# Layer 1's ring of gathered rows: 10 rows for u and 12 for v in place of 8 and 8, and one score block moved two stages earlier

## The chip, the core and the metric

The kernel runs as one program on one core of one Trainium2 chip. The metric is the device time of one execution in microseconds (us); lower is better. The five compute engines have an instruction stream each and run in the order written: PE (matmuls, with weight loads that the profile lists as PEld), DVE (vector), ACT (scalar), POOL (GpSimd, which here issues the indirect gathers) and SP (which issues the plain loads and stores). They meet at semaphores.

## The reference

Two trunk layers over 256 latent and 256 context tokens of 1024 floats: attention, then a retrieval of experts. Layer 1 handles the 256 latent tokens alone. The retrieval, for each token:

```python
s1 = einsum('chd,nd->chn', q[..., :half], keys1); s2 = ...   # 8 heads, 128 + 128 keys
v1, i1 = top_k(s1, 16); v2, i2 = top_k(s2, 16)
sv, si = top_k(all sums v1 + v2, 16)                          # 16 experts per head
idx = e1 * 128 + e2;  g = softmax(sv)
a = gelu(einsum('chkd,cd->chk', u_tab[idx], xc))              # 16 dot products per head
out = einsum('chk,chkd->cd', g * a, v_tab[idx])               # weighted sum of 16 rows
```

So each token takes 8 x 16 rows of 1024 floats from the table u and as many from the table v, both in device memory.

## The kernel before

Tokens lie on the 128 partitions, so layer 1 has two tiles of tokens. A chunk is one tile and one head: 16 gathers of u rows and 16 of v rows, each a DMA_INDIRECT that brings one row of 1024 floats to each of 128 partitions (512 KB). Layer 0 has 32 chunks, layer 1 has 16, numbered 32 to 47; layer 1 thus gathers 512 times. Below, u0, u1, ... and v0, v1, ... count layer 1's gathers from its start, and a quad is four of them.

The rows land in `RING`: u in rows 0 to 7, v in rows 8 to 15. DVE makes a dot product from each u row (`dots`, L693) and counts it in `dotted`; PE multiplies the v rows into `acc` with the weights in `ST` (`vsums`, L1165) and counts each in `vsum`. POOL issues in one fixed order, written by `gather_u` and `gather_v`: for each quad q of a chunk, four u gathers of this chunk and then four v gathers of the chunk before. A gather waits until its row is free: u number n waits for dot n - 8, v number n for `vsum` n - 8. At the end come 16 v gathers without u.

`SCHEDULE` is one list of stages that every engine walks. `gather_stages` writes for layer 1 the stages ("experts", 1, tile, head, quad) and, after the n-th of them (n from 0), the fill items that `fills1` puts at n. Fill items are the rest of the layer's work: `score` (PE computes queries of two heads and their scores, L1365 and L1373; ACT copies them out, L1109 and L1115), `topk` in parts 0, 1, 2 (DVE's selection for two heads), `ixT` and `ixD` (the indices turned for the v gathers). Heads 0 and 1 are chosen ahead of the first chunk. `choose(f, 1, 0, 1, (0, 1, 2, 3, 4))` puts parts 0, 1, 2 of heads 2 and 3 at fills 0, 1, 2. Part 2 has DVE wait for an exponential that ACT makes at the same item (L1119):

```python
op(expand(IE[:, q % 2, :, :], IF[:, :, :], 2))
dve.wait_ge(texp.sem, texp.at(*name))
op(nc.vector.tensor_reduce(out=SM[:, :], in_=SV[:, :, :], axis=AX.X, op=ALU.add))   # L952
```

After a chunk's fourth quad stands `weights`: ACT's Gelu (L1124), DVE's product (L978, L714), PE's spread of it (L1397) and ACT's copy to `ST` (L1126).

The query weights come through `WR`, three slots of 1 MB each (L582, on SP's queue). A slot is loaded again once the last query matmul that reads it is done. The layer's last score block, heads 6 and 7, has two halves; the second takes the slot of the block before (heads 4 and 5), so SP issues it when that block's queries are done. After heads 6 and 7 nothing uses `WR`.

Of the kernel before, what the change touches and what calls it, by code (L numbers as in the profile page):

```python
# [23 lines left out]
P = 128  # L24
D = 1024
# [12 lines left out]
PH = 8  # L38
TOPK = 16
NKEYS = 128  # L40
NEXP = NKEYS * NKEYS
NU = NV = 8
PAIR = 2 * TOPK


# [177 lines left out]
def fills1():  # L223
    lat = (0, 1)
    f = {}
    put(f, 0, ("ixT", 1, 0, 0), ("score", 1, lat, (4, 5)))
    put(f, 1, ("ixD", 1, 0, 0))
    put(f, 4, ("score", 1, lat, (6, 7)))
    put(f, 7, ("bc", 1, LAT, G2))
    choose(f, 1, 0, 1, (0, 1, 2, 3, 4))  # L230
    choose(f, 1, 0, 2, (8, 9, 10, 11, 12))
    choose(f, 1, 0, 3, (14, 15, 16, 17, 18))
    choose(f, 1, 1, 0, (20, 21, 22, 23, 24))
    choose(f, 1, 1, 1, (26, 27, 28, 29, 30))
# [123 lines left out]
def program(nc, t):  # L358
# [3 lines left out]
    with es:  # L362
# [10 lines left out]
        BC = sb("BC", [P, 5, D])  # L373
        SCR = sb("SCR", [P, 4096])
        WR = sb("WR", [P, WSLOTS, KC // 2, CW])
        RING = sb("RING", [P, NU + NV, D])
        U, V = RING[:, 0:NU, :], RING[:, NU:NU + NV, :]
        G1B, G2B = BC[:, 0, :], (BC[:, 3, :], BC[:, 4, :])
        BCF = BC[:, 0:3, :].rearrange("p a b -> p (a b)")

# [96 lines left out]
        texp = Count(sem("texp"), topks)  # L477
        chosen = Count(sem("chosen"), topks)
        scores_used = Count(sem("scores_used"), topks)
        u_in = [sem(f"u_in{i}") for i in range(NU)]  # L480
        v_in = [sem(f"v_in{i}") for i in range(NV)]
        dotted, gelud, weighted, vsum, updated = (sem(n) for n in ("dotted", "gelud", "weighted", "vsum", "updated"))
        dch, ach = sem("dch"), sem("ach")
        stored = sem("stored")
# [107 lines left out]
        @block.gpsimd  # L592
        def _(pool):
            nc.gpsimd.memset(ident[:, :], 0.0).then_inc(consts, 1)
            nc.gpsimd.memset(MK[:, :, :], 0.0).then_inc(consts, 1)
            pool.wait_ge(consts, 2)
            nc.gpsimd.affine_select(out=ident[:, :], in_=ident[:, :], compare_op=ALU.not_equal, fill=1.0,
                                    base=0, pattern=[[-1, P]], channel_multiplier=1).then_inc(consts, 1)

            nc.gpsimd.affine_select(out=MK[:, 0, :], in_=MK[:, 0, :], compare_op=ALU.is_ge, fill=MASKED,  # L600
                                    base=0, pattern=[[-1, P]], channel_multiplier=1).then_inc(consts, 1)

            nc.gpsimd.affine_select(out=MK[:, 1, :], in_=MK[:, 1, :], compare_op=ALU.is_ge, fill=MASKED,
                                    base=0, pattern=[[1, P]], channel_multiplier=-1).then_inc(consts, 1)
            nc.gpsimd.iota(IOI[:, :], pattern=[[1, NCAND]], base=0, channel_multiplier=0).then_inc(consts, 1)
            tables = {"u": t["p_u"].rearrange("l n d -> (l n) d"), "v": t["p_v"].rearrange("l n d -> (l n) d")}

            def gather(table, ring, n, rows, slot_in):
                pool.indirect_dma_start(out=ring[:, n % NU, :], out_offset=None, in_=tables[table],  # L609
                                        in_offset=bass.IndirectOffsetOnAxis(ap=rows, axis=0)).then_inc(slot_in[n % NU], 16)  # L610

            def gather_u(c, s):
                if c > 0 or s >= NU:
                    pool.wait_ge(dotted, c * TOPK + s - NU + 1)
                col = (c % PH) * TOPK + s
                gather("u", U, s, IDX[:, (c // PH) % 2, col:col + 1], u_in)

            def gather_v(c, s):
                if c > 0 or s >= NV:
                    pool.wait_ge(vsum, c * TOPK + s - NV + 1)  # L620
                col = (c % PH) * TOPK + s
                gather("v", V, s, IDV[:, (c // PH) % 2, col:col + 1], v_in)

            def turned(l, c):
                tile, h = ORDER[l][(c - 32 * l) // PH], c % PH
                pool.wait_ge(*evac(("ixT", l, tile, h // 2)))

            for s in SCHEDULE:
                if s[0] == "experts":
                    _, l, tile, h, q = s  # L630
                    c = chunk0(l, tile) + h
                    if q == 0:
                        pool.wait_ge(chosen.sem, chosen.at("topk", l, tile, h // 2))
                        if c > 32 * l:
                            turned(l, c - 1)
                    for s_ in range(4 * q, 4 * q + 4):
                        gather_u(c, s_)
                    if c > 32 * l:
                        for s_ in range(4 * q, 4 * q + 4):
                            gather_v(c - 1, s_)  # L640
                elif s[0] == "experts_end":
                    l = s[1]
                    c = chunk0(l, ORDER[l][-1]) + PH - 1
                    turned(l, c)
                    for s_ in range(TOPK):
                        gather_v(c, s_)


        @block.vector
        def _(dve):  # L650
# [35 lines left out]
                            op(nc.vector.match_replace(out=rows, in_to_replace=vals[:, 0:8], in_values=rows, imm_value=LOWEST))  # L686
                        after()

            def dots(c, q):

                for s in range(4 * q, 4 * q + 4):
                    dve.wait_ge(u_in[s % NU], 16 * (2 * c + s // NU + 1))
                    nc.vector.scalar_tensor_tensor(out=U[:, s % NU, :], in0=U[:, s % NU, :], scalar=1.0,  # L693
                                                   in1=acc[:, 1, :], op0=ALU.mult, op1=ALU.mult,
                                                   accum_out=A[:, c % 2, s:s + 1]).then_inc(dotted, 1)
                last[0] = (dotted, c * TOPK + 4 * q + 4)
# [29 lines left out]
            for s in SCHEDULE:  # L726
# [233 lines left out]
                elif kind == "ixD":  # L960
                    _, l, tile, q = s
                    name = ("ixT", l, tile, q)
                    ready(name)
                    taken(nc.vector.tensor_copy(IDV[:, chunk0(l, tile) // PH % 2, 2 * q * TOPK:2 * (q + 1) * TOPK],
                                                bank(name)[:, 0:2 * TOPK]), name)
                elif kind == "experts":
                    _, l, tile, h, q = s
                    after()
                    if (h, q) == (0, 0):
                        ready(("xin", l, tile))  # L970
                    dots(chunk0(l, tile) + h, q)
# [158 lines left out]
        def _(pe):  # L1130
# [19 lines left out]
            def tr(out, in_, k=P):  # L1150
                return nc.tensor.transpose(out, in_, ident[0:k, 0:k])  # L1151

            def vsums(c, q):

                n, h = c // PH, c % PH
                if q == 0:
                    pe.wait_ge(*evac(("wT", c)))
                if (h, q) == (0, 0) and n > 0:
                    pe.wait_ge(updated, 2 * n)
                for s in range(4 * q, 4 * q + 4):  # L1160
                    pe.wait_ge(v_in[s % NV], 16 * (2 * c + s // NV + 1))
                for hf in range(2):
                    for g in range(4):
                        s = 4 * q + g
                        ins = nc.tensor.matmul(acc[32 * g:32 * g + 32, 0, hf * 512:hf * 512 + 512], ST[:, c % 2, s, :],  # L1165
                                               V[:, s % NV, hf * 512:hf * 512 + 512],
                                               start=((h, q) == (0, 0)), stop=((h, q) == (PH - 1, 3)))
                        if hf == 1:
                            ins.then_inc(vsum, 1)
# [1 line left out]
            for s in SCHEDULE:  # L1171
# [226 lines left out]
                elif kind == "experts":  # L1398
                    _, l, tile, h, q = s
                    c = chunk0(l, tile) + h  # L1400
                    if c > 32 * l:
                        vsums(c - 1, q)
                elif kind == "experts_end":
                    c = chunk0(s[1], ORDER[s[1]][-1]) + PH - 1
                    for q in range(4):
                        vsums(c, q)


# [47 lines left out]
```

## Time and profile before

| what | us |
|---|---|
| median of 3 runs (2594.03 to 2603.54) | 2597.66 |
| profiled execution, its own time | 2605.83 |
| its span, first to last instruction | 2604.0 |
| PE, DVE, POOL, ACT busy | 1429.6, 1535.9, 1487.9, 335.6 |
| mean GB/s over the span | 357 |

Times of rows count from the span's start. The gathers of layer 1 begin at 1901.74 us. A timeline row gives start, duration, engine, line, operation, and in brackets how long the engine was idle before it and what ended that. A window row gives its length, the busy time and count of PE, PEld, DVE, ACT and POOL, PE's granted clock (1.00 is full), the DMA engines' busy share and GB/s.

### The profile page before, as it was taken

How to read it: one execution, taken by the hardware profiler on the slowest of the kernel's cores; microseconds unless marked ns; L12 is line 12 of the kernel's file. 1: busy time of each engine (PE TensorE's matmuls, PEld its weight loads, DVE VectorE, ACT ScalarE, POOL GpSimd, SP SyncE). 2: the span in 40 equal slices, each digit the busy share in tenths (PEclk: the TensorE clock that was granted, in tenths of full speed). 3: DMA queues.
4: the chain of work that ended last, by engine and by line, in shares of the span. 5: the costliest groups of instructions: out<-in, count | busy, mean ns of one | idle time of the engine just before them, and what ended most of it. 6: DMA issues, size and time to landing. Idle time of an engine off the chain costs nothing.

```text
span 2604.0 us, 21455 instructions
## 1 busy us (share of the span) xinstructions
PE 1429.6 (55%) x6942; PEld 631.5 (24%) x6942; DVE 1535.9 (59%) x3968; ACT 335.6 (13%) x660; POOL 1487.9 (57%) x1546
## 2 busy tenths in 40 slices
PE   7896763556666654455344533359865433443343
PEld 3456420123314431112101201027553000100000
DVE  1327769769755566555665655417186776487452
ACT  2321111122201100010101000015111000000000
POOL 0003667776766575655677677610047777777773
PEclk9998786677788876667555766679877566556655
DMA  9716999999999999999999999951279999999996
GB/s 349 258 49 247 407 405 409 409 409 360 391 406 407 406 400 405 404 405 403 407 408 409 404 405 409 383 178 34 87 284 399 409 409 409 409 407 406 410 410 259
DMA packets 282573, 928.49 MB, mean 357 GB/s; under 512 B 27600, under 2 KB 28384, under 8 KB 282208
## 3 DMA queue, kind: packets, MB, share of 16 engines
q0 software_dynamic: 221184, 805.40, 78.3%
q1 hardware_dynamic: 61280, 121.73, 12.7%
q8 instruction: 57, 0.93, 0.1%
q14 instruction: 52, 0.43, 0.0%
HBM read 925.98 MB, written 1.05 MB: 356 GB/s over the span
## 4 chain that ended last, share of the span: by engine, by line
DMA 31%; PE 24%; POOL 23%; DVE 10%; issue 10%; ACT 2%; SPq 0%; POOLq 0%; DVEq 0%; ACTq 0%
POOL RING L609 23%; DMA RING<-in_p_v,IDV 22%; DMA RING<-in_p_u,IDX 9%; PE acc L1165 7%; PE wk L1227 4%; PE wk L1365 4%; DVE RING L693 3%; PE wk L1350 3%; PE wk L1151 1%; PE wk L1194 1%; DVE TI L682 1%; PE wk L1309 1%; PE acc L1267 1%; DVE TV L679 1%; ACT HT L1021 1%
## 5 line engine op out<-in xcount | busy, mean ns | idle before, releaser
L693 DVE SCALAR_TENSOR_TENSOR RING<-RING,acc 128x1024 f32<-128x1024 f32 x768 | 920.3, 1219 | 572.8 <-DMA RING<-in_p_u,IDX 526.0
L1165 PE MATMUL acc<-RING,ST 128*32 128x512 f32 x3072 | 627.7, 960 | 996.4 <-DMA RING<-in_p_v,IDV 993.7
L609 POOL DMA_INDIRECT RING<-in_p_u,IDX x768 | 739.3, 963 | 670.1 <-DVE WG L957 402.9
L609 POOL DMA_INDIRECT RING<-in_p_v,IDV x768 | 747.0, 973 | 428.2 <-PE acc L1165 221.9
L1165 PEld LDWEIGHTS acc<-RING,ST 128*32 128x32 f32 x3072 | 121.8, 148 | 1396.5 <-issue 1382.2
L1365 PE MATMUL wk<-HT,WR 128*128 128x256 f32 x768 | 185.1, 406 | 27.4 <-DMA WR<-in_p_w_q 25.4
L1365 PEld LDWEIGHTS wk<-HT,WR 128*128 128x128 f32 x768 | 156.9, 206 | 61.5 <-issue 35.1
L1227 PE MATMUL wk<-WR,HT 128*128 128x512 f32 x256 | 116.5, 612 | 6.1 <-DMA WR<-in_o_w_in 3.9
L1124 ACT ACTIVATE GA<-A 128x16 f32<-128x16 f32 x48 | 10.3, 215 | 709.9 <-DVE RING L693 709.8
L1397 PE MATMUL wk<-SELW,WE 128*128 128x512 f32 x96 | 77.5, 900 | 38.0 <-DVE WE L714 38.0
L1126 ACT ACTIVATE ST<-wk 128x512 f32<-128x512 f32 x48 | 28.7, 597 | 391.8 <-PE wk L1397 391.8
L679 DVE MAX8 TV<-SCR 128x8 f32<-128x128 f32 x192 | 41.9, 281 | 52.8 <-ACT SCR L1115 51.2
L1227 PEld LDWEIGHTS wk<-WR,HT 128*128 128x128 f32 x256 | 49.5, 196 | 70.8 <-issue 63.3
L693 DVE DVE_READ_ACCUMULATOR RING<-RING,acc 128x1 f32 x768 | 63.2, 82 | 0.0
L707 DVE TENSOR_TENSOR acc<-acc,BC 128x1024 f32<-128x1024 f32 x6 | 7.4, 1232 | 93.5 <-PE acc L1165 93.5
L1151 PE MATMUL wk<-ident,SCR 128*128 128x128 f32 x272 | 42.6, 300 | 30.9 <-DVE SCR L884 25.8
L682 DVE FIND_INDEX8 TI<-TV,SCR 128x8 uint32<-128x128 f32 x192 | 51.2, 285 | 0.0
L978 DVE TENSOR_TENSOR WT<-GA,WG 128x16 f32<-128x16 f32 x48 | 8.4, 176 | 72.4 <-ACT GA L1124 72.4
L901 DVE TENSOR_TENSOR wk<-wk,BC 128x512 f32<-128x512 f32 x12 | 7.8, 694 | 70.7 <-PE wk L1350 70.7
L860 DVE TENSOR_REDUCE STM<-acc 128x2 f32<-128x1024 f32 (+1 forms) x28 | 27.9, 996 | 34.9 <-PE acc L1273 22.8
L1397 PEld LDWEIGHTS wk<-SELW,WE 128*128 128x128 f32 x96 | 21.4, 279 | 110.2 <-issue 63.1
L1109 ACT ACTIVATE QS<-wk 128x512 f32<-128x512 f32 x24 | 14.3, 597 | 254.3 <-PE wk L1365 254.3
(177 smaller groups left out, 1526.4 us busy)
## 6 DMA issues: line engine op xcount, KB each, us to landing
WR<-in_ada_w SPq DMA_DIRECT2D x31, 1024.0 KB, 13.2
WR<-in_p_w_q SPq DMA_DIRECT2D x24, 1024.0 KB, 9.0
RING<-in_ada_w SPq DMA_DIRECT2D x17, 1024.0 KB, 13.7
WR<-in_o_w_in SPq DMA_DIRECT2D x14, 1024.0 KB, 14.0
RING<-in_p_u,IDX POOLq DMA_INDIRECT x768, 12.3
RING<-in_p_v,IDV POOLq DMA_INDIRECT x768, 11.8
WR<-in_e_w_in SPq DMA_DIRECT2D x8, 1024.0 KB, 15.2
WR<-in_e_w_out SPq DMA_DIRECT2D x7, 1024.0 KB, 13.4
```

What stands on the lines that cost most here:

```text
L609: pool.indirect_dma_start(out=ring[:, n % NU, :], out_offset=None, in_=tables[table], in_offset=bass.IndirectOffsetOnAxis(ap=rows, axis=0) ...
L679: op(nc.vector.max(out=vals[:, h:h + 8], in_=rows))
L682: op(nc.vector.max_index(out=idxs[:, h:h + 8], in_max=vals[:, h:h + 8], in_values=rows))
L693: nc.vector.scalar_tensor_tensor(out=U[:, s % NU, :], in0=U[:, s % NU, :], scalar=1.0, in1=acc[:, 1, :], op0=ALU.mult, op1=ALU.mult, accum ...
L860: op(nc.vector.tensor_reduce(out=m[:, 0, :], in_=att_scores(name), axis=AX.X, op=ALU.max))
L1126: taken(nc.scalar.activation(ST[:, c % 2, :, :].rearrange("p s n -> p (s n)"), bank(("wT", c)), ACT.Copy), ("wT", c))
L1151: return nc.tensor.transpose(out, in_, ident[0:k, 0:k])
L1165: ins = nc.tensor.matmul(acc[32 * g:32 * g + 32, 0, hf * 512:hf * 512 + 512], ST[:, c % 2, s, :], V[:, s % NV, hf * 512:hf * 512 + 512], s ...
L1227: ins = nc.tensor.matmul(bank(s, a), HT[:, 4 * jh + jj, tile * P:tile * P + P], w[:, jj, :], start=(jh == 0 and jj == 0), stop=(jh == 1 an ...
L1350: ins = nc.tensor.matmul(bank(s, a), YT[l][tile][:, 4 * jh + jj, :], w[:, jj, :], start=(jh == 0 and jj == 0), stop=(jh == 1 and jj == 3))
L1365: ins = nc.tensor.matmul(o[:, half * n:half * n + n], w[j // 4][:, j % 4, cols], HT[:, j, tiles[0] * P:tiles[0] * P + n], start=(j == 0), ...
L1397: done(nc.tensor.matmul(o, WE[:, c % 2, :], SELW[:, :, :].rearrange("p s n -> p (s n)"), start=True, stop=True))
```

## The change

Layer 1's u ring becomes `RING` rows 0 to 9 and its v ring `RING` rows 10 to 15 with six rows made of the three `WR` slots (16 to 21). u number n then waits for dot n - 10, v number n for `vsum` n - 12. The first use of a `WR` row (v6 to v11) waits until the last query matmul of heads 6 and 7 is done. The first use of each other row in layer 1 waits for all dots and sums of layer 0. The score block of heads 6 and 7 moves from fill 4 to fill 2; as it is put before `choose` is called, it stands in fill 2 ahead of topk part 2 of heads 2 and 3. Semaphores of arrival are now one per row. Layer 0's rings keep 8 and 8.

```diff
-NU = NV = 8
+NROWS = 16
+URING = (tuple(range(8)), tuple(range(10)))
+VRING = (tuple(range(8, 16)), tuple(range(10, 22)))
...
-    put(f, 4, ("score", 1, lat, (6, 7)))
+    put(f, 2, ("score", 1, lat, (6, 7)))
...
+def ring_row(rings, l, n):
+
+    r = rings[l][n % len(rings[l])]
+    before = sum(len(range(k[m].index(r), gathers(m), len(k[m]))) for m in range(l) for k in (URING, VRING) if r in k[m])
+    return r, before + n // len(rings[l]) + 1
...
+        WROWS = WR[:, :, :, :].rearrange("p s k n -> p (s k n)").rearrange("p (r d) -> p r d", d=D)
...
+            def gather(table, rings, l, n, rows):
+                r, _ = ring_row(rings, l, n)
+                if r >= NROWS and n < len(rings[l]):
+                    pool.wait_ge(*made(("score", 1, (0, 1), (6, 7), "Q", 7)))
+                pool.indirect_dma_start(out=row(r), out_offset=None, in_=tables[table],
+                                        in_offset=bass.IndirectOffsetOnAxis(ap=rows, axis=0)).then_inc(row_in[r], 16)
+
+            def gather_u(l, c, s):
+                n = (c - 32 * l) * TOPK + s
+                if n >= len(URING[l]):
+                    pool.wait_ge(dotted, c * TOPK + s - len(URING[l]) + 1)
+                elif l > 0:
+                    pool.wait_ge(dotted, 32 * l * TOPK)
+                    pool.wait_ge(vsum, 32 * l * TOPK)
...
+            def gather_v(l, c, s):
+                n = (c - 32 * l) * TOPK + s
+                if n >= len(VRING[l]):
+                    pool.wait_ge(vsum, c * TOPK + s - len(VRING[l]) + 1)
```

`dots` and `vsums` take their row and its count from `ring_row` in the same way.

## Rows read from the trace of the kernel before

**Rows 1.** The page: GB/s moved in 40 equal slices of the span

```profile
GB/s 349 258 49 247 407 405 409 409 409 360 391 406 407 406 400 405 404 405 403 407 408 409 404 405 409 383 178 34 87 284 399 409 409 409 409 407 406 410 410 259
```

**Rows 2.** Windows of layer 1's gathers: middle, tail, start

```profile
1995.00:2550.00 555.00, 221.94 (x922) 48.68 (x914) 362.00 (x892) 28.91 (x46) 415.75 (x433) 0.58 1.03 409
...
2555.00:2592.00 37.00, 18.46 (x86) 3.66 (x82) 5.36 (x10) 2.10 (x3) 14.98 (x16) 0.64 0.74 264
...
1902.00:1928.00 26.00, 15.96 (x70) 13.81 (x70) 16.58 (x67) 2.39 (x4) 14.85 (x16) 0.74 0.94 351
1928.00:1948.00 20.00, 7.25 (x39) 6.32 (x39) 19.17 (x46) 3.41 (x6) 12.21 (x13) 0.77 0.88 329
...
1948.00:1963.00 15.00, 14.51 (x59) 9.53 (x58) 8.80 (x17) 1.19 (x2) 11.34 (x13) 0.74 1.02 410
1963.00:1990.00 27.00, 17.99 (x110) 10.81 (x109) 14.70 (x25) 3.76 (x7) 17.11 (x19) 0.87 1.00 383
```

**Rows 3.** Two windows of 2 us around the first stop

```profile
1932.00:1934.00 2.00, 2.00 (x17) 1.92 (x16) 2.00 (x5) 0.94 (x2) 1.15 (x2) 1.00 0.15 34
...
1938.00:1940.00 2.00, 0.00 (x0) 0.00 (x0) 1.97 (x2) 0.00 (x0) 1.55 (x1) 0.69 0.94 326
```

**Rows 4.** Timeline of POOL at the start: u0, u12, u13, u16, v12

```profile
1901.74 0.94 POOL L609 DMA_INDIRECT RING<-in_p_u,IDX  x1 [186.54 <-DVE WG L957]
...
1923.20 0.93 POOL L609 DMA_INDIRECT RING<-in_p_u,IDX  x1 [5.98 <-DVE RING L693]
1924.43 0.93 POOL L609 DMA_INDIRECT RING<-in_p_u,IDX  x1 [0.30 <-DVE RING L693]
...
1932.54 0.94 POOL L609 DMA_INDIRECT RING<-in_p_u,IDX  x1 [4.43 <-DVE RING L693]
...
1972.98 0.93 POOL L609 DMA_INDIRECT RING<-in_p_v,IDV  x1 [4.71 <-PE acc L1165]
```

**Rows 5.** Timeline of DVE: dot 11, part 2 behind the exponential, dot 12

```profile
1933.94 1.21 DVE L693 SCALAR_TENSOR_TENSOR RING<-RING,acc 128x1024 f32<-128x1024 f32 x1
...
1941.12 0.18 DVE L952 TENSOR_REDUCE SM<-SV 128x2 f32<-128x32 f32 x1
...
1941.84 1.22 DVE L693 SCALAR_TENSOR_TENSOR RING<-RING,acc 128x1024 f32<-128x1024 f32 x1
```

**Rows 6.** Timeline of PE: queries of heads 4, 5 and of 6, 7

```profile
1915.75 16.98 PE L1365 MATMUL wk<-HT,WR 128*128 128x256 f32 x64 [10.04 <-DMA WR<-in_p_w_q]
...
1954.13 14.89 PE L1365 MATMUL wk<-HT,WR 128*128 128x256 f32 x64
```

**Rows 7.** Timeline of ACT: the exponential, behind the copies of heads 4, 5

```profile
1935.10 0.22 ACT L1119 ACTIVATE SV<-SV 128x32 f32<-128x32 f32 x1
```

**Rows 8.** SP's loads: L582 landing, 1852 to 1900

```profile
DMA to landing us min/median/max: 5.1/5.1/5.1
```

**Rows 9.** The same of 1900 to 1904, and the issue at 1932.76

```profile
DMA to landing us min/median/max: 12.0/12.0/12.0
...
1932.76 0.37 SPq L582 DMA_DIRECT2D WR<-in_p_w_q  x1
```

**Rows 10.** Timeline of POOL in the tail: last chunk's v quads 0, 1, 3

```profile
2558.84 0.94 POOL L609 DMA_INDIRECT RING<-in_p_v,IDV  x1 [6.08 <-PE acc L1165]
...
2568.40 0.94 POOL L609 DMA_INDIRECT RING<-in_p_v,IDV  x1 [4.89 <-PE acc L1165]
...
2582.26 0.94 POOL L609 DMA_INDIRECT RING<-in_p_v,IDV  x1 [4.24 <-PE acc L1165]
```

**Rows 11.** Timeline of PE in the tail

```profile
2554.47 3.64 PE L1165 MATMUL acc<-RING,ST 128*32 128x512 f32 x16 [6.60 <-DMA RING<-in_p_v,IDV]
...
2570.86 1.92 PE L1165 MATMUL acc<-RING,ST 128*32 128x512 f32 x16 [0.69 <-ACT ST L1126]
...
2591.50 3.64 PE L1165 MATMUL acc<-RING,ST 128*32 128x512 f32 x16 [4.41 <-DMA RING<-in_p_v,IDV]
```

**Rows 12.** Timeline of DVE: the last dot

```profile
2559.40 1.22 DVE L693 SCALAR_TENSOR_TENSOR RING<-RING,acc 128x1024 f32<-128x1024 f32 x1
```

More of the change, by code:

```diff
@@ L252, in chunk0, with gathers @@
     return 32 * l + PH * ORDER[l].index(t)
+def gathers(l):
+    return TOPK * PH * len(ORDER[l])
+def ring_row(rings, l, n):
+    r = rings[l][n % len(rings[l])]
+    before = sum(len(range(k[m].index(r), gathers(m), len(k[m]))) for m in range(l) for k in (URING, VRING) if r in k[m])
+    return r, before + n // len(rings[l]) + 1
 def work_order():
@@ L375, in program @@
         WR = sb("WR", [P, WSLOTS, KC // 2, CW])
-        RING = sb("RING", [P, NU + NV, D])
-        U, V = RING[:, 0:NU, :], RING[:, NU:NU + NV, :]
+        RING = sb("RING", [P, NROWS, D])
+        WROWS = WR[:, :, :, :].rearrange("p s k n -> p (s k n)").rearrange("p (r d) -> p r d", d=D)
         G1B, G2B = BC[:, 0, :], (BC[:, 3, :], BC[:, 4, :])
@@ L479, in program @@
         scores_used = Count(sem("scores_used"), topks)
-        u_in = [sem(f"u_in{i}") for i in range(NU)]
-        v_in = [sem(f"v_in{i}") for i in range(NV)]
+        row_in = [sem(f"row_in{i}") for i in range(max(r for ring in URING + VRING for r in ring) + 1)]
         dotted, gelud, weighted, vsum, updated = (sem(n) for n in ("dotted", "gelud", "weighted", "vsum", "updated"))
@@ L518, in slot_rows, with row @@
             return RING[:, r:r + 2, :].rearrange("p a b -> p (a b)").rearrange("p (k n) -> p k n", k=KC // 2)
+        def row(r):
+            return RING[:, r, :] if r < NROWS else WROWS[:, r - NROWS, :]
         def block_used(name):
@@ L606, in _ @@
             tables = {"u": t["p_u"].rearrange("l n d -> (l n) d"), "v": t["p_v"].rearrange("l n d -> (l n) d")}
[L608 to L614, printed above, removed]
-                col = (c % PH) * TOPK + s
[L616 to L620, printed above, removed]
+            def gather(table, rings, l, n, rows):
[11 more added lines that the diff above has]
+                    pool.wait_ge(vsum, 32 * l * TOPK)
+                col = (c % PH) * TOPK + s
+                gather("u", URING, l, n, IDX[:, (c // PH) % 2, col:col + 1])
+            def gather_v(l, c, s):
+                n = (c - 32 * l) * TOPK + s
+                if n >= len(VRING[l]):
+                    pool.wait_ge(vsum, c * TOPK + s - len(VRING[l]) + 1)
                 col = (c % PH) * TOPK + s
-                gather("v", V, s, IDV[:, (c // PH) % 2, col:col + 1], v_in)
+                gather("v", VRING, l, n, IDV[:, (c // PH) % 2, col:col + 1])
             def turned(l, c):
@@ L636, in _ @@
                     for s_ in range(4 * q, 4 * q + 4):
-                        gather_u(c, s_)
+                        gather_u(l, c, s_)
                     if c > 32 * l:
                         for s_ in range(4 * q, 4 * q + 4):
-                            gather_v(c - 1, s_)
+                            gather_v(l, c - 1, s_)
                 elif s[0] == "experts_end":
@@ L645, in _ @@
                     for s_ in range(TOPK):
-                        gather_v(c, s_)
+                        gather_v(l, c, s_)
         @block.vector
@@ L687, in topk16, with dots @@
                         after()
-            def dots(c, q):
+            def dots(l, c, q):
                 for s in range(4 * q, 4 * q + 4):
-                    dve.wait_ge(u_in[s % NU], 16 * (2 * c + s // NU + 1))
-                    nc.vector.scalar_tensor_tensor(out=U[:, s % NU, :], in0=U[:, s % NU, :], scalar=1.0,
+                    r, uses = ring_row(URING, l, (c - 32 * l) * TOPK + s)
+                    dve.wait_ge(row_in[r], 16 * uses)
+                    nc.vector.scalar_tensor_tensor(out=row(r), in0=row(r), scalar=1.0,
                                                    in1=acc[:, 1, :], op0=ALU.mult, op1=ALU.mult,
@@ L970, in _ @@
                         ready(("xin", l, tile))
-                    dots(chunk0(l, tile) + h, q)
+                    dots(l, chunk0(l, tile) + h, q)
                     if tile != ORDER[l][0] and (h, q) == (0, 3):
@@ L1151, in tr, with vsums @@
                 return nc.tensor.transpose(out, in_, ident[0:k, 0:k])
-            def vsums(c, q):
+            def vsums(l, c, q):
                 n, h = c // PH, c % PH
+                rows = [ring_row(VRING, l, (c - 32 * l) * TOPK + s) for s in range(4 * q, 4 * q + 4)]
                 if q == 0:
@@ L1159, in vsums @@
                     pe.wait_ge(updated, 2 * n)
-                for s in range(4 * q, 4 * q + 4):
-                    pe.wait_ge(v_in[s % NV], 16 * (2 * c + s // NV + 1))
+                for r, uses in rows:
+                    pe.wait_ge(row_in[r], 16 * uses)
                 for hf in range(2):
@@ L1165, in vsums @@
                         ins = nc.tensor.matmul(acc[32 * g:32 * g + 32, 0, hf * 512:hf * 512 + 512], ST[:, c % 2, s, :],
-                                               V[:, s % NV, hf * 512:hf * 512 + 512],
+                                               row(rows[g][0])[:, hf * 512:hf * 512 + 512],
                                                start=((h, q) == (0, 0)), stop=((h, q) == (PH - 1, 3)))
@@ L1401, in _ @@
                     if c > 32 * l:
-                        vsums(c - 1, q)
+                        vsums(l, c - 1, q)
                 elif kind == "experts_end":
@@ L1405, in _ @@
                     for q in range(4):
-                        vsums(c, q)
+                        vsums(s[1], c, q)
 INPUTS = ["x", "c", "ctx", "c_ctx", "ada_w", "ada_b", "norm1_g", "norm2_g", "final_g", "e_w_in", "e_q_norm_g",
```

## The prediction, made before the changed kernel ran

> **What bounds the kernel now.** I read the page's slices first. From slice 31 to slice 39 the core moves 406 to 410 GB/s, and the same figure stands in most of layer 0's gathers [rows 1]. One window over the middle of layer 1 says it sharper: 555 us at 409 GB/s, DMA share 1.03, with PE busy 222 and DVE 362 of the 555 [rows 2]. So the gathers are bound by what the DMA engines move. One gather is 524,288 bytes, hence 1.28 us at 409 GB/s, and 512 of them are 656 us. POOL needs 1.24 us for each (1923.20 to 1924.43) [rows 4], just less. A deeper ring can't make those 656 us shorter; it can only fill the time in which the DMA engines have nothing to do. That time I take from the windows, as length x (1 - rate/409) [rows 2]:
>
> - 1902 to 1928: 3.7 us, mostly the start of the first gather.
> - 1928 to 1948: 3.9 us. u16 waits for dot 8, behind DVE's topk; POOL idles 4.43 us and between 1932 and 1934 only 34 GB/s flow [rows 3, 4].
> - 1963 to 1990: 1.7 us. v12 waits for quad 1's sums, which PE makes only after the queries of heads 6 and 7 (1954.13 + 14.89); POOL idles 4.71 us [rows 4, 6].
> - 2555 to 2592: 13.1 us, the tail.
>
> All that the two new depths can win is these last three, 18.7 us or 0.7%. Then I read the timelines of POOL, DVE, PE, ACT and SP for both ends, since each wait there must be placed again.
>
> **u's two more rows, at the start.** u12 waited for dot 4 and POOL idled 5.98 us [rows 4]; now u12 and u13 wait for dots 2 and 3, done before, and leave near 1916.6. u16 and u17 wait for dots 6 and 7 and leave near 1927. Up to 1928 the queue had been given 16 gathers and two weight loads (8.39 + 2.10 = 10.49 MB) and had moved 26 x 351 GB/s = 9.13 MB [rows 2], so it ran dry 1.36 MB or 3.3 us later, at 1931.3. Two more gathers carry it 2.6 us further, to 1933.9. Flow began again about 1934.3 in the old trace, 1.8 us after u16's issue at 1932.54 [rows 3, 4]; u18 leaves at that time now. The first stop is closed but for 0.4 us.
>
> **The score block in fill 2.** This is the part with a price. Its second weight half is issued at 1932.76, when the queries of heads 4 and 5 are done [rows 9]; that doesn't move. PE starts when it has landed. A load alone takes 5.1 us [rows 8]; the one issued near 1903.5, two loads beside gathers, took 12.0 [rows 9]. Ends: 1937.9 and 1944.8. One load whose bytes share the engines evenly with gathers is 2.1 MB, 5.1 us from 1934.3, thus 1939.4; I take 1940.0.
>
> The Trainium skill says the same of the sharing (DMA: Bandwidth & Descriptors, section "Queues, rings and completion order"): each engine takes turns between the queues that have work, a packet at a time. Without turns, with the load served first, it would land at 1937.9 and the sum below would be 2.1 us lower; no row of the old trace has a lone load among gathers.
>
> From PE's start to the end of the exponential: in the block before, 1915.75 to 1935.32, that is 19.6 us, with queries of 16.98 us that began at the lower clock [rows 6, 7]. PE has been idle since 1934.6 and the granted clock fell between 1938 and 1940 (0.69) [rows 3], so I take 19.6 and not 2 us less. ACT walks the same list: the copies of heads 6 and 7 stand ahead of the exponential of heads 2 and 3. It ends at 1940.0 + 19.6 = 1959.6, and was at 1935.32 before [rows 7].
>
> DVE comes to its wait for it at 1941.1 [rows 5] and stands for 18.5 us. Queued behind it: the rest of part 2, dot 12, and with dot 12 everything POOL wants next. From L952 to the end of dot 12 are 1.94 us (1941.12 to 1943.06) [rows 5]: 1961.6. In POOL's order stand u18, u19, v0 to v3, u20, u21 (dot 11 ended at 1935.15 [rows 5]), then u22, which waits for dot 12: issue at 1961.9, flow at 1963.7. The wait for the `WR` rows stands two gathers further (v6) and asks for queries that end near 1957; it costs nothing, being covered by this one.
>
> When does the queue run dry? Given by then: 26 gathers (13.63 MB), three loads (3.15) and the final gain (0.52), 17.30 MB. By 1934.3, 11.54 MB are through; the other 5.76 take 14.1 us: 1948.4. The DMA engines then stand still for 15.3 us.
>
> The bill at 1963.7: before, 9.13 + 6.58 + 6.15 + 0.28 = 22.14 MB had moved by then (three windows and 0.7 us) [rows 2]; now 17.30. The lack, 4.84 MB, is 11.8 us. The restart adds part of what the first start lost (3.7 us less some 1.7 of pure delay; ends 0 and 2), I take 1.0. The old 1.7 us of 1963 to 1990 go away: v12 is the first v that waits for a sum, and POOL comes to it 18 gathers after 1961.9, near 1984, when quad 0's sums (possible from about 1970) are long done. Start: 11.8 + 1.0 - 1.7 = +11.1 us.
>
> DVE is then 18 us late, but a chunk of gathers takes 41 us and DVE some 20 us of dots and at most 17 of topk, so it catches up behind the landings. PE's later work only moves into idle time.
>
> **The middle** stays at 409 GB/s: nothing. Layer 0 has the same rings: nothing. The two added waits on layer 0's counts are met long before 1901.74: nothing.
>
> **The tail.** Before, the last 16 v gathers are let go by PE's sums: v quads 0, 1 and 3 of the last chunk found POOL idle 6.08, 4.89 and 4.24 us, each for the sums two quads back [rows 10, 11]. With 12 rows each waits for the sums three back. Call L the landing of the last u quad (2559.3 before: last dot at 2559.40 [rows 12]). At 1.28 us a gather, 20 v gathers follow it. v quad 2 waits for the sums of the chunk before's quad 3: L + 5.1 + 3.7 = L + 8.8, flow at L + 10.7, wanted at L + 15.4. The last quad waits for sums of quad 0, behind the weights: L + 5.1 + 3.7 + 2.1 + 0.7 + 3.7 + 0.1 = L + 15.4, flow at L + 17.2, wanted at L + 20.5. None is late, the nearest by 3 us. So of 13.1 us there stay the run-out of the last gathers and the 0.6 us to the window's end, some 2.6; the tail gives back 10.5 us (ends 0 and 12). Behind the last landing nothing changes: last sums at 2591.50, end of span 12.5 us later.
>
> **Sum.** +11.1 - 10.5 = +0.6 us on the profiled execution's own time, 2605.83 to 2606.4. It lies 8.2 us above the median of the runs, so the median goes from 2597.66 to about 2598.3. The two ends nearly cancel: no change that a measurement tells apart, which for this kernel is 0.5%, or 13 us, either way.
>
> **Rivals.**
>
> - The exponential doesn't hold DVE (ACT gets to it first, or DVE's lateness is covered). Then POOL runs on to v6 near 1948.3 and waits there for the queries' end near 1957; flow at 1958.8 with 30 gathers given. Before, 20.13 MB had moved by then, now 19.40: 1.8 us behind, + 1.0 - 1.7 = +1.1, and -10.5 in the tail: -9.4, 2588.3. For it: the old trace shows no such hold. Against: ACT's order is written out in the list. 12 in 100.
> - The other side: the tail gives nothing back. Place: the last four v quads. If the last quad waits 3 us longer than I count, gains begin to shrink; below 11.1 us given back in the tail the kernel is slower than before, with nothing it stands at +11.1, 2608.8. For it: L + 15.4 is a long chain through Gelu, DVE, PE and ACT. 15 in 100.
> - PE's clock stays low through the queries of heads 6 and 7. The old 16.98 against 14.89 means some 4 us of low clock; all low would be 29.8, 12.8 us more, and each goes straight into the stop: 2611.1. Against: the block before got the full clock within its stretch. 4 in 100.
> - Neither end stops at all, all but the first 3.7 us filled: -16, 2582. It would need the queries' weights sooner; 4 in 100.
>
> **Numbers.** My forecast has 65 in 100; by the load's ends (-2.1, +4.8), the restart (1 either way) and the runs' own spread its range is 2593 to 2604. For 8 in 10 it must reach the first two rivals: 2587 to 2609. Faster by over 0.5% (below 2584.7): 5 in 100, the last rival and a little. Slower by over 0.5% (above 2610.6): 8 in 100, the third rival and a tail that fails with a late load. Within 0.5%: 87.
>
> **What would show it.** Queries of heads 6 and 7 on PE from about 1940. DVE idle some 18 us ahead of the reduce of part 2, released by ACT's exponential. One POOL idle of some 19 us ending near 1962, released by a dot, and after v6 none by PE. GB/s near zero from 1948 to 1963, and full from 1928 to 1948. In the last 45 us full rate until about 5 us before the last landing, POOL released by PE with little idle. I am wrong if DVE isn't held, if the queue is not dry at 1949, or if the tail's rate still has holes.

## The result: slower by a third of a per cent, just past the forecast range

| kernel | median of the runs, us | lowest to highest |
|---|---|---|
| before | 2600.70 (12 runs) | 2594.03 to 2605.03 |
| changed | 2609.88 (12 runs) | 2605.76 to 2612.12 |

The ratio is 1.0034, 95% interval 1.0026 to 1.0043: 9.2 us slower, inside the 0.5% that I had named as no change, but clear of zero at this number of runs and 0.9 us past my upper end of 2609. A second timing gave 1.0028 (1.0019 to 1.0038), 7.3 us. The profiled execution took 2608.21 us, its span 2606.3.

The page's slices of the changed kernel; counted from 1, slices 30 and 31 hold the start of layer 1's gathers (they answer to [rows 1]):

```profile
GB/s 349 257 49 251 405 406 408 409 409 370 394 406 407 405 403 405 404 405 403 404 409 409 405 401 409 377 162 34 97 266 354 409 409 409 409 410 409 410 410 302
```

Windows of the changed kernel (columns as in [rows 2]):

```profile
1928.00:1948.00 20.00, 10.80 (x48) 9.21 (x47) 8.75 (x10) 1.63 (x4) 8.97 (x8) 0.74 0.86 338
1948.00:1963.00 15.00, 8.65 (x48) 7.66 (x46) 5.28 (x12) 3.87 (x7) 2.73 (x3) 0.89 0.11 29
1963.00:1990.00 27.00, 12.45 (x54) 3.37 (x54) 20.15 (x37) 0.88 (x3) 20.29 (x23) 0.56 1.00 385
...
1995.00:2550.00 555.00, 217.18 (x932) 48.86 (x924) 366.08 (x920) 31.98 (x50) 421.24 (x439) 0.62 1.03 409
2555.00:2592.00 37.00, 17.92 (x94) 3.52 (x86) 10.22 (x18) 2.10 (x3) 14.97 (x16) 0.74 0.94 362
```

The middle is the same 409 GB/s. The window from 1948 to 1963, which moved 410 GB/s before [rows 2], now moves 29. The window from 2555 moves 362 in place of 264, but the two can't be compared as they stand: the last dot now comes 9.6 us later, so this window opens 14 us ahead of it and not 4.4. From 1963 to 1990 the one loses 1.7 us and the other 1.6: before by v12's stop, now by the restart. POOL of the changed kernel, where it stood idle near the start (u0, u14, u16, u18, u22), answers to [rows 4]:

```profile
1899.07 0.94 POOL L629 DMA_INDIRECT RING<-in_p_u,IDX  x1 [186.71 <-DVE WG L983]
...
1918.84 0.94 POOL L629 DMA_INDIRECT RING<-in_p_u,IDX  x1 [2.69 <-DVE RING L719]
...
1922.86 0.94 POOL L629 DMA_INDIRECT RING<-in_p_u,IDX  x1 [1.84 <-DVE IDV L990]
...
1927.70 0.94 POOL L629 DMA_INDIRECT RING<-in_p_u,IDX  x1 [2.67 <-DVE RING L719]
...
1959.66 0.94 POOL L629 DMA_INDIRECT RING<-in_p_u,IDX  x1 [20.55 <-DVE RING L719]
```

One stop of 20.55 us ahead of u22, released by a dot. What held DVE, read backwards through its timeline, ACT's, PE's and SP's (they answer to [rows 5 to 7] and [rows 9]):

```profile
1957.43 0.19 DVE L978 TENSOR_REDUCE SM<-SV 128x2 f32<-128x32 f32 x1 [20.55 <-ACT SV L1145]
1958.16 1.22 DVE L719 SCALAR_TENSOR_TENSOR RING<-RING,acc 128x1024 f32<-128x1024 f32 x1
```

```profile
1954.84 0.60 ACT L1135 ACTIVATE QS<-wk 128x512 f32<-128x512 f32 x1 [6.31 <-PE wk L1392]
...
1956.68 0.60 ACT L1141 ACTIVATE SCR<-wk 128x512 f32<-128x512 f32 x1 [0.36 <-PE wk L1400]
1957.18 0.22 ACT L1145 ACTIVATE SV<-SV 128x32 f32<-128x32 f32 x1
```

```profile
1938.78 16.02 PE L1392 MATMUL wk<-HT,WR 128*128 128x256 f32 x64 [9.20 <-DMA WR<-in_p_w_q]
```

```profile
1927.76 0.37 SPq L599 DMA_DIRECT2D WR<-in_p_w_q  x1
```

A load issued at 1927.76 lets PE start at 1938.78; the copies of heads 6 and 7 end near 1957.2; only then does ACT make the exponential of heads 2 and 3, whose input had been ready since 1926; DVE wakes 20.55 us late. The tail, POOL, DVE and PE (answers to [rows 10 to 12]):

```profile
2558.10 0.94 POOL L629 DMA_INDIRECT RING<-in_p_v,IDV  x1 [4.50 <-PE acc L1192]
...
2567.84 0.94 POOL L629 DMA_INDIRECT RING<-in_p_v,IDV  x1 [5.08 <-PE acc L1192]
...
2578.08 0.94 POOL L629 DMA_INDIRECT WR<-in_p_v,IDV  x1 [5.58 <-PE acc L1192]
```

```profile
2569.00 1.22 DVE L719 SCALAR_TENSOR_TENSOR RING<-RING,acc 128x1024 f32<-128x1024 f32 x1
```

```profile
2584.26 0.89 PE L1192 MATMUL acc<-RING,ST 128*32 128x512 f32 x2 [2.76 <-DMA WR<-in_p_v,IDV]
...
2594.26 3.24 PE L1192 MATMUL acc<-RING,ST 128*32 128x512 f32 x16 [3.07 <-DMA RING<-in_p_v,IDV]
```

POOL still idles there, 4.5 to 5.6 us, where I had expected little; but the sums of the last v quads start 5.0 us apart to the end (2584.26, 2589.27, 2594.26), which is the pace of four gathers. The last sums begin 25.3 us after the last dot, and 32.1 us after it before [rows 11, 12].

### The profile page after: what moved, and what is told of

Same layout as the page of the kernel before. It is cut to its first block, busy times and chain, and to the rows that moved or that the text cites. A ratio compares the mean times of both kernels' runs of the same rounds, so it can differ in the third digit from the quotient of the medians.

```text
span 2606.3 us, 21464 instructions
## 1 busy us (share of the span) xinstructions
PE 1416.4 (54%) x6942; PEld 630.3 (24%) x6942; DVE 1535.5 (59%) x3968; ACT 335.5 (13%) x660; POOL 1486.1 (57%) x1546
## 4 chain that ended last, share of the span: by engine, by line
DMA 32%; PE 25%; POOL 24%; issue 9%; DVE 8%; ACT 2%; SPq 1%; POOLq 0%; DVEq 0%; ACTq 0%
DMA RING<-in_p_v,IDV 22%; POOL RING L629 20%; PE acc L1192 7%; DMA RING<-in_p_u,IDX 7%; PE wk L1392 6%; PE wk L1254 4%; POOL WR L629 3%; PE wk L1377 3%; DVE RING L719 3%; DMA WR<-in_p_v,IDV 1%; PE wk L1177 1%; DMA WR<-in_p_w_q 1%; PE wk L1336 1%; PE acc L1294 1%; PE wk L1221 1%
## 5 line engine op out<-in xcount | busy, mean ns | idle before, releaser
L1192 PE MATMUL acc<-RING,ST 128*32 128x512 f32 x2568 | 546.4, 936 | 884.1 <-DMA RING<-in_p_v,IDV 757.4
L629 POOL DMA_INDIRECT RING<-in_p_v,IDV x642 | 619.6, 965 | 370.9 <-PE acc L1192 199.6
L1192 PEld LDWEIGHTS acc<-RING,ST 128*32 128x32 f32 x2568 | 106.3, 146 | 1229.6 <-issue 1217.5
L1192 PE MATMUL acc<-WR,ST 128*32 128x512 f32 x504 | 146.9, 1025 | 127.3 <-DMA WR<-in_p_v,IDV 127.3
L629 POOL DMA_INDIRECT WR<-in_p_v,IDV x126 | 120.2, 954 | 43.7 <-issue 36.0
L1424 PE MATMUL wk<-SELW,WE 128*128 128x512 f32 x96 | 71.1, 831 | 35.0 <-DVE WE L740 35.0
L1152 ACT ACTIVATE ST<-wk 128x512 f32<-128x512 f32 x48 | 28.7, 597 | 382.5 <-PE wk L1424 382.5
L1192 PEld LDWEIGHTS acc<-WR,ST 128*32 128x32 f32 x504 | 25.5, 155 | 176.6 <-issue 176.6
## 6 DMA issues: line engine op xcount, KB each, us to landing
WR<-in_ada_w SPq DMA_DIRECT2D x31, 1024.0 KB, 12.3
RING<-in_p_u,IDX POOLq DMA_INDIRECT x768, 12.8
```

Of the source, the lines that this page charges most:

```text
L629: pool.indirect_dma_start(out=row(r), out_offset=None, in_=tables[table], in_offset=bass.IndirectOffsetOnAxis(ap=rows, axis=0)).then_inc(r ...
L1152: taken(nc.scalar.activation(ST[:, c % 2, :, :].rearrange("p s n -> p (s n)"), bank(("wT", c)), ACT.Copy), ("wT", c))
L1424: done(nc.tensor.matmul(o, WE[:, c % 2, :], SELW[:, :, :].rearrange("p s n -> p (s n)"), start=True, stop=True))
```

## The experiments

Layer 1 from its first gather on can be cut in three at points that every profile shows: first gather to last dot, last dot to the start of the last sums, and these to the end of the span. All profiles of this study, with the time against before from the timed runs:

| kernel | first gather at | to last dot | to last sums | to end | sum, us | ratio (95%) |
|---|---|---|---|---|---|---|
| before | 1901.74 | 657.7 | 32.1 | 12.5 | 702.3 | |
| before, second profile | 1898.14 | 655.5 | 33.4 | 12.3 | 701.3 | |
| before, third profile | 1899.80 | 655.6 | 33.0 | 12.4 | 701.0 | |
| changed | 1899.07 | 669.9 | 25.3 | 12.0 | 707.2 | 1.0034 (1.0026 to 1.0043) |
| changed, second profile | 1894.86 | 674.5 | 25.3 | 12.1 | 711.8 | 1.0028 (1.0019 to 1.0038) |
| move alone | 1898.64 | 669.2 | 32.8 | 12.5 | 714.6 | 1.0053 (1.0039 to 1.0067) |
| rings alone | 1899.00 | 669.3 | 25.3 | 12.4 | 707.1 | 1.0026 (1.0017 to 1.0035) |
| block behind part 2 | 1896.21 | 664.7 | 25.3 | 10.7 | 700.7 | 0.9999 (0.9990 to 1.0007) |
| block at fill 3 | 1893.49 | 665.3 | 25.3 | 10.7 | 701.3 | 1.0016 (1.0007 to 1.0025) |
| 12 late v rows | 1900.09 | 655.0 | 25.3 | 10.7 | 691.0 | 0.9967 (0.9956 to 0.9978) |
| 14 late v rows | 1903.16 | 655.7 | 25.3 | 10.7 | 691.6 | 0.9962 (0.9949 to 0.9974) |
| and u in v's rows | 1899.85 | 653.4 | 25.3 | 12.4 | 691.2 | 0.9967 (0.9954 to 0.9980) |
| and part 2 later | 1898.62 | 652.5 | 25.3 | 12.5 | 690.2 | 0.9949 (0.9935 to 0.9962) |

**The move alone.** The kernel before with

```diff
-    put(f, 4, ("score", 1, lat, (6, 7)))
+    put(f, 2, ("score", 1, lat, (6, 7)))
```

> The kernel before with the score block of heads 6 and 7 at fill 2 and the rings left at 8 and 8. Theory A (the exponential of heads 2 and 3 stands behind that block's copies on ScalarE and holds VectorE, and with it dot 12): VectorE idle near 20 us ahead of the reduce in topk part 2, POOL stopped until dot 12 has ended, and with nothing won in the tail +12 to +15 us on the median of before. Rival (the hold is harmless, the changed kernel's loss is the wait for the weight slots or the slots themselves): within 3 us of before.

2615.02 us, +0.53%, 13 to 14 us and inside my 12 to 15. DVE, then POOL:

```profile
1953.48 0.19 DVE L952 TENSOR_REDUCE SM<-SV 128x2 f32<-128x32 f32 x1 [14.81 <-ACT SV L1119]
```

```profile
1955.71 0.94 POOL L609 DMA_INDIRECT RING<-in_p_u,IDX  x1 [14.82 <-DVE RING L693]
```

With the rings untouched the same hold appears (14.81 us; I had said near 20), stops POOL for the same 14.82 us and costs 13.0 us to the last dot against before's mean of 656.2. The hold and its price are shown; no ring row is needed for them. Why it is shorter here than in the changed kernel is told below, with the load.

**The rings alone.** The changed kernel with the block back at fill 4, the reverse of the diff above.

> The changed kernel with the score block back at fill 4. VectorE isn't held, but v6 needs a weight slot and waits for queries that end near 1969 us instead of 1955. Theory A (each of the two waits by itself stops the gathers for about as long): POOL idle some 20 us ahead of v6, released by PE, DMA dry for about 17 us, and +5 to +8 us on before. Rival (only the move costs, the rings bring their gain as soon as it is undone): 5 to 9 us faster than before.

2607.19 us, +0.26%, which is 5 to 7 us, as I had said, and no gain:

```profile
1964.21 0.94 POOL L629 DMA_INDIRECT WR<-in_p_v,IDV  x1 [19.31 <-PE wk L1392]
```

v6 finds its weight slot in use and POOL stands 19.31 us for PE's queries. So both parts of the change stop the gathers once, by two different waits, for about as long; together they don't add, since the later wait is over when the earlier ends.

**The block behind part 2.** The changed kernel with

```diff
-    put(f, 2, ("score", 1, lat, (6, 7)))
...
     choose(f, 1, 0, 1, (0, 1, 2, 3, 4))
+    put(f, 2, ("score", 1, lat, (6, 7)))
```

> The changed kernel with the score block still at fill 2 but listed behind topk part 2, so that the exponential comes first on ScalarE. VectorE then does dots 12 to 15 and is held later, by the Gelu of the first chunk, which now stands behind the copies. Theory A: POOL gets as far as v5 and waits for the queries (near 1955); 4 more gathers are out, the dry stretch shrinks from 17 us to about 7: 8 to 11 us faster than the changed kernel, within 3 us of before. Rival (the exponential's place doesn't matter): as the changed kernel, +9.

2601.07 us, the time of before, and 0.29 to 0.35% less than the changed kernel in its two timings:

```profile
1959.28 0.18 DVE L1004 TENSOR_TENSOR WT<-GA,WG 128x16 f32<-128x16 f32 x1 [19.49 <-ACT GA L1150]
```

```profile
1955.52 0.94 POOL L629 DMA_INDIRECT WR<-in_p_v,IDV  x1 [13.84 <-PE wk L1392]
```

The order of two items in one list is worth 7.5 to 9 us. DVE is still held 19.49 us, now by the Gelu, but four dots are done by then and POOL gets as far as v6. The dry stretch shrinks less than I had said (about 7 us): the 15 us from 1945 on move 126 GB/s, which is 10.4 us missing.

**The block at fill 3.** As the changed kernel, with `put(f, 3, ...)`.

> The changed kernel with the score block at fill 3, behind the first chunk's weights: neither the exponential nor the Gelu is held, PE spreads the weights first and the queries end near 1964. Theory A (the wait of v6 for the slots alone is left): POOL idle some 15 us ahead of v6, DMA dry about 11 us, -1 to +3 us against before. Rival (without a hold of VectorE there is no loss at the start): 6 to 9 us faster than before.

2606.23 us, +0.16% (0.07 to 0.25), 4 us; I had said -1 to +3.

```profile
1954.23 0.94 POOL L629 DMA_INDIRECT WR<-in_p_v,IDV  x1 [15.65 <-PE wk L1392]
```

DVE has no hold left (0.28 us ahead of the weights), and a stop of 15.65 us by the slots alone remains. Its profiled execution, 2596.7, is the fastest of its runs, so the 701.3 of the table flatters it.

**Late rows, 12 and 14.** Block at fill 4, u in rows 0 to 7 as before, v in rows 8 to 15 up to v11, and then in a longer ring. Each gather now waits for the last reader of its row, from a plan that is written out ahead:

```diff
+def row_of(l, kind, n):
+    if kind == "u":
+        return n % 8
+    if l == 0 or n < 12:
+        return 8 + n % 8
+    return (16, 17, 18, 19, 12, 13, 14, 15, 8, 9, 10, 11)[(n - 12) % 12]
```

and for 14 `(16, 17, 18, 19, 20, 21, 12, 13, 14, 15, 8, 9, 10, 11)[(n - 12) % 14]`.

> Score block at fill 4 as before, u in rows 0 to 7, v in rows 8 to 15 for its first twelve gathers and from v12 on in 12 rows, four of them weight slots (the first of those is free at about the time that POOL comes to it). So the start is that of before and only the tail is deeper. Theory A (the tail gives back 6 to 7 us, read from the landings: last u landing to last v landing 25.2 us in the changed kernel, 32.1 before): 6 to 8 us faster than before. Rival of the prediction (10.5 us, read from the bytes): 10 to 12 faster. Rival (the weight slots as rows cost something of their own): same or slower than before.

> As the kernel with 12 late v rows, but with all six slot rows, 14 in all. Theory A (the tail is bound by the landings already at 12): within 1.5 us of it. Rival (each further row of lead buys more tail): 2 us or more faster than it.

2592.67 and 2591.19 us, -0.33% and -0.38%, against before's 2601.34; these are 8.6 and 9.9 us. With 12:

```profile
1967.15 0.94 POOL L653 DMA_INDIRECT WR<-in_p_v,IDV  x1 [1.47 <-PE wk L1407]
```

```profile
2555.10 1.22 DVE L734 SCALAR_TENSOR_TENSOR RING<-RING,acc 128x1024 f32<-128x1024 f32 x1
```

```profile
2580.37 1.92 PE L1207 MATMUL acc<-WR,ST 128*32 128x512 f32 x16 [1.48 <-DMA WR<-in_p_v,IDV]
```

Taken in at v12 the slots make POOL wait 1.47 us. The tail is 25.3 us with 12 rows as with 14, so 12 are enough. The timed 8.6 us lie between my 6 to 8 by the landings and my 10 to 12 by the bytes, and their interval (5.7 to 11.4) can't tell these apart. The rows can: of the 10.5 us between this profile and the mean of before's three (691.0 against 701.5), 7.6 lie between the last dot and the last sums, 1.7 behind these and 1.2 ahead of the last dot. The weight slots as rows cost nothing that these runs show.

**u8 to u11 in v's rows.** As 14 late rows, with

```diff
     if kind == "u":
-        return n % 8
+        return (0, 1, 2, 3, 4, 5, 6, 7, 12, 13, 14, 15)[n] if l == 1 and n < 12 else (n - 12 * l) % 8
```

> As the kernel with 14 late v rows, and u8 to u11 lie in the rows that v4 to v7 take afterwards, so that u16 waits for dot 4 instead of dot 8. Theory A (the first stop of before, 3.9 us missing between 1928 and 1948, is filled): 2.5 to 4 us faster than 14 late rows, in all 9 to 12 us faster than before. Rival (the fill only moves the stop to u20, which still waits for dot 12): as 14 late rows.

2591.98 us, the time of 14 late rows: the rival, within what these runs tell apart. Windows of it:

```profile
1926.00:1930.00 4.00, 4.00 (x20) 3.51 (x20) 3.76 (x21) 0.00 (x0) 2.87 (x4) 1.00 1.03 410
1930.00:1934.00 4.00, 2.81 (x21) 2.52 (x19) 3.96 (x7) 2.33 (x5) 2.99 (x4) 1.00 1.03 411
...
1942.00:1946.00 4.00, 0.72 (x1) 0.50 (x2) 3.65 (x9) 0.21 (x1) 3.09 (x4) 0.50 0.96 351
1946.00:1950.00 4.00, 3.98 (x18) 1.69 (x20) 4.00 (x9) 0.60 (x1) 2.84 (x4) 0.50 0.95 334
```

```profile
1941.29 0.94 POOL L653 DMA_INDIRECT RING<-in_p_u,IDX  x1 [5.50 <-DVE RING L734]
```

The hole before 1934 is filled, and part of it comes back behind a stop of 5.50 us ahead of u20, which waits for dot 12, behind topk part 2. The profile has 2.3 us less to the last dot than with 14 late rows (653.4 for 655.7), and 1.7 us more behind the last sums.

**Part 2 later.** The kernel just told, with

```diff
-    choose(f, 1, 0, 1, (0, 1, 2, 3, 4))
+    choose(f, 1, 0, 1, (0, 1, 3, 6, 7))
```

> The kernel with 14 late v rows and u8 to u11 in the rows of v4 to v7, and topk part 2 of heads 2 and 3 moved from fill 2 to fill 3, behind dots 12 to 15 (its ixT and ixD to fills 6 and 7). Theory A (VectorE's order decides when u20 may start: dot 12 then ends some 6 us sooner): no POOL idle ahead of u20 (5.5 us in the kernel before this step), DMA rate whole from 1942 to 1954, 1.5 to 3 us faster than that kernel, 10 to 13 us faster than before. Rival (the stop only moves on to the next u that waits for a dot behind part 2): the same time as that kernel.

2588.54 us, -0.51% (0.38 to 0.65): 13 us faster than before and 20 us faster than the changed kernel (2608.85 in its second timing, taken beside this one).

```profile
1942.00:1954.00 12.00, 9.89 (x42) 6.18 (x43) 11.11 (x22) 0.00 (x0) 9.16 (x10) 0.70 1.03 409
```

The stop ahead of u20 is gone and these 12 us run full, so that DVE's order set it is shown. What it is worth is not: I had said 1.5 to 3 us less than the kernel before this step, the profiles differ by 1.0 us, and the two ratios by 4.7 us with intervals that overlap.

**Both kernels profiled again.**

> The kernel before, profiled a second time: how much of a difference between two profiles is not the kernel's. From the first gather of layer 1 to the end of the span the first profile has 702.3 us (2604.0 - 1901.74) and the changed kernel 707.2 (2606.3 - 1899.07), which is 4.9 us, while the medians differ by 9.2. Theory A (the missing 4 us are chance of the profiled executions): 698 to 703 us here. Theory B (they lie ahead of layer 1's gathers, where the changed kernel would then be slower in general): 702 to 703 again.

> The kernel before, a third profile: 701 to 703 us from the first gather of layer 1 to the end, whatever the time of its first gather.

> The changed kernel once more, timed anew and profiled a second time. Its first timing gave 9.2 us over before, while from layer 1's first gather on the profiles of the two kernels differ by only 5 to 6 us (707.2 against 702.3 and 701.3). Theory A (the rest is chance between timings): a ratio near 1.0025, and 706 to 708 us from the first gather on. Theory B (some 3 us more lie ahead of layer 1 in every execution): a ratio of 1.0034 again, and a first gather later than before's 1898 to 1902 us.

Before repeats: 701.3 and 701.0 us from the first gather. The changed kernel doesn't: 711.8 after 707.2. Its ratio is theory A's, its 711.8 us are not; against theory B, its first gather comes at 1894.86 and so no later than before's. Its stop and what set it, POOL, DVE, SP and PE:

```profile
1959.33 0.94 POOL L629 DMA_INDIRECT RING<-in_p_u,IDX  x1 [23.69 <-DVE RING L719]
```

```profile
1957.10 0.19 DVE L978 TENSOR_REDUCE SM<-SV 128x2 f32<-128x32 f32 x1 [23.69 <-ACT SV L1145]
```

```profile
1926.09 0.37 SPq L599 DMA_DIRECT2D WR<-in_p_w_q  x1
```

```profile
1938.88 15.58 PE L1392 MATMUL wk<-HT,WR 128*128 128x256 f32 x64 [10.98 <-DMA WR<-in_p_w_q]
```

The hold is 23.69 us this time. Two things make it longer: the load was issued 31.2 us after the first gather in place of 28.7, and it took 12.8 us to PE's start in place of 11.0. What I had put down to chance of the profiles is the length of the hold itself. The mean of the two, 709.5, less before's 701.5 is 8.0 us, between the two timed differences (9.2 and 7.3); as far as two profiles can tell, nothing is left for layer 0.

## Why the prediction was wrong

Against the means of three and two profiles (656.25, 32.84, 12.42 before; 672.21, 25.27, 12.06 changed), my sum reads:

| term | predicted | measured |
|---|---|---|
| to the last dot | +11.1 | +16.0 |
| last dot to last sums | -10.5 | -7.6 |
| to the end | 0 | -0.4 |
| sum | +0.6 | +8.0 |

**The mechanism held.** DVE held by an exponential behind the block's copies, POOL stopped for dot 12 ahead of u22, v6's wait covered, the first stop nearly closed (410 GB/s from 1925 to 1930 in the first profile of the changed kernel), the middle untouched, the tail's landings at full pace: each is in the trace, and the two single undoings gave the times that follow from it. One of my signs of being wrong did come: the tail's rate still has holes. Two terms of the sum were mis-sized, both to the same side.

**"I take 1940.0" was the first.** From the load's issue to PE's start I took 7.2 us; 11.0 and 12.8 were measured, close to my upper end of 12.0. I had let the load's bytes flow from 1934.3, when the old kernel's queue started again after its first stop. But the change closes that stop, so the load meets a queue that is full. The block behind part 2, which has the deeper u ring too, took 12.0 us (issue at 1927.18, PE's start at 1939.17). The move alone keeps the old ring and its first stop, and there the load, issued at 1927.30, took 7.5 us; POOL, then PE:

```profile
1930.02 0.93 POOL L609 DMA_INDIRECT RING<-in_p_u,IDX  x1 [4.43 <-DVE RING L693]
```

```profile
1934.78 16.08 PE L1365 MATMUL wk<-HT,WR 128*128 128x256 f32 x64 [5.66 <-DMA WR<-in_p_w_q]
```

So my 7.2 us was right for one part of the change and wrong for the two together. It rests on one profile of the move alone against three with the deeper ring. It also explains the shorter hold of the move alone: of the 5.7 us between 14.81 and 20.55, the load is 3.5, and for the other 2.2 DVE came later to its wait.

In the first profile an earlier issue hid the slow load: the block before ended 28.7 us after the first gather in place of 31.0, and u22 left 60.6 us after it where I had 60.2. In the second it left after 64.5. On the rule of turns that the prediction cites: a load served first would land in about 5 us, and that is excluded; but even turns in bytes, which I had read into it, fit only the 7.5 us beside the partly idle queue (286 to 362 GB/s in the windows of 2 us from 1926 to 1936). The restart was also slower, 310 GB/s over 8 us (1.9 us lost, 1.0 taken), and the queue ran dry about 45.7 us after the first gather, 1.0 us sooner than counted. The windows of the changed kernel's two profiles, first and second:

```profile
1944.00:1962.00 18.00, 12.65 (x67) 11.16 (x65) 4.47 (x11) 3.79 (x6) 1.87 (x2) 0.94 0.09 23
1962.00:1970.00 8.00, 6.33 (x22) 2.20 (x22) 7.62 (x16) 0.81 (x2) 6.03 (x7) 0.50 0.90 310
```

```profile
1925.00:1930.00 5.00, 2.90 (x21) 2.58 (x20) 4.93 (x8) 1.79 (x3) 4.09 (x4) 1.00 0.86 323
...
1936.00:1944.00 8.00, 5.12 (x17) 4.30 (x18) 0.00 (x0) 0.00 (x0) 0.00 (x0) 0.63 0.79 313
1944.00:1962.00 18.00, 12.31 (x65) 10.88 (x63) 4.80 (x11) 3.79 (x6) 2.06 (x3) 0.92 0.05 10
```

By length x (1 - rate/409) the stop is 17.0 us in the first and 19.4 (1.9 and 17.6, rounded) in the second; I had 15.3. In the first profile the longer stop and the slower restart are all that parts its +13.7 us to the last dot from my +11.1. In the second a dip ahead of the stop (323 GB/s from 1925 to 1930) takes another 1.1 us.

**"The tail gives back 10.5 us" was the second.** I had followed the landings (last dot + 25.6 us to the last of them, 25.3 measured) and then priced the tail by bytes: of 13.1 us missing, 2.6 were to stay. Before, the last dot stood 32.1 us ahead of the last sums, which prices the tail at 6.5 us from rows that were in my text; all profiles together make it 7.6. By bytes more stays than I had said. The first of these windows of the changed kernel lies around its last dot as 2555 to 2592 lay before, the second reaches from the last dot to the last sums:

```profile
2564.60:2601.60 37.00, 18.21 (x98) 3.75 (x90) 9.02 (x14) 2.24 (x4) 11.23 (x12) 0.78 0.68 258
2569.00:2594.30 25.30, 12.02 (x70) 2.69 (x72) 1.69 (x4) 2.10 (x3) 10.29 (x11) 0.80 0.82 307
```

The first moves 9.5 MB, 23.3 us at 409 GB/s, and its bytes have ended by 2594.8, 30.2 us after its start: 6.9 us stay missing where I had 2.6. The second moves 7.8 MB, the bytes of 15 gathers, while 20 of them land; some 5 were through before the last dot. So the landings can keep full pace while the rate has holes. In the changed kernel the quad that POOL issued from 2567.84 on counts as landed at 2584.26, with nothing else issued until 2578.08; but the rate falls away from 2576 on, so its bytes, all but some 0.14 MB, were through by 2578:

```profile
2574.00:2576.00 2.00, 1.77 (x12) 0.54 (x16) 0.00 (x0) 0.00 (x0) 0.00 (x0) 0.50 1.04 414
2576.00:2578.00 2.00, 2.00 (x13) 0.38 (x6) 0.00 (x0) 0.00 (x0) 0.00 (x0) 0.59 0.65 258
2578.00:2580.00 2.00, 1.31 (x6) 0.21 (x9) 0.00 (x0) 1.06 (x2) 1.62 (x2) 1.00 0.29 70
```

With the load at my own upper end (+4.8) and the tail at 6.5 us my sum would have been 11.1 + 4.8 - 6.5 = +9.4 us, 0.36%.

**The rivals.** That the exponential doesn't hold DVE is excluded by the two DVE rows and by the 7.5 to 9 us that its place in the list is worth. That the tail gives nothing back is excluded by 25.3 against 32.8. The clock came up within the queries (granted clock 0.50 from 1940 to 1942, 1.00 from 1944 on; 16.02 us in all). That neither end stops is excluded by the stop of 20.55 us. None of them is what happened: the result lies on the side of the second, by sizes and not by its mechanism.

**The range.** I counted it from 2597.66, the median of three runs; twelve runs put the kernel before at 2600.70. The measured +9.2 on the old median is 2606.9, inside; it is those 3.0 us of the base that carry the result past 2609. But +9.2 lies outside what I gave the forecast by itself (2593 to 2604): there I let the load vary, and not the credit of the tail.

Two readings of mine were off and changed nothing in the sum. Counted from 1, it is slices 32 to 39 that move 406 to 410 GB/s; slice 31 moves 399. And the 14.89 us of queries [rows 6] are not all at the full clock, since two other profiles of before have 14.08, so that the third rival's price was some 11 us and not 12.8.

What stays open is why the same load beside a full queue takes 11.0 us once and 12.8 the next time, and what holds a landing back behind its bytes.

## What to carry to other kernels

Where the DMA engines are the bound, more buffers are worth at most the holes in their rate, and each hole must be followed to the wait that ends last: here 12 rows fed the tail, and the same change opened a bigger hole at the start. Price a hole by the landings that come sooner, not by the bytes that are missing. Price a load by the queue that it will meet in the new kernel: here, by one profile against three, the part of the change that filled a hole made the other part's load slower. Before an item is moved forward in a list that every engine walks in order, look at what stands behind it on each engine: a copy that waits for weights blocked an exponential that had been ready for 31 us. And a slot that comes free late should enter a ring at the turn at which it is free, not at the first.

## What the runs showed of the hardware

- A load of 1 MB took 5.1 us alone [rows 8]. It let PE start 11.0, 12.0 and 12.8 us after its issue with a full queue of gathers beside it, and 7.5 us where POOL stood idle for 4.43 us around its issue.
- How far the bytes run ahead of the landing isn't one number: some 6 us for the quad issued from 2567.84 on in the changed kernel, 1 to 2 us for the last quad of either kernel (the rate falls to 57 GB/s from 2592 on and the sums start at 2594.26; before, to 113 GB/s from 2590 on and 2591.50). Holes in the rate overstated what filling them gave: 10.5 us expected, 7.6 measured.
- The last quad's sums took 1.92 us where PE had been idle for 1.5 to 1.8 us ahead of them, and 3.24 to 3.64 us in the other kernels, idle 1.3 to 7.3 us, so a short idle doesn't settle it. The granted clock over them was 1.00 (2.4 GHz) in the four profiles with 1.92 us and 0.50 to 0.57 (1.2 GHz, or nearly all of it) in the nine others. With 12 late rows the end of the span comes 1.7 us sooner than with part 2 later (10.7 against 12.5). The better fed kernel can end at the lower clock.
